# Moving one token-list product, its copy, and one modulation unit to other places in the order of work

## The diff under test

TensorE computes the token list of pair 1 (`chosen_tokens(0, ...)`) behind `picked_tokens` instead of ahead of it. VectorE copies that list out (`listed(0, 1, 2)`) two instructions earlier, ahead of the last reduction and the write of `plan`. One modulation unit of layer 1, with its two weight slabs and its row copy on ScalarE, moves from the third projection step of layer 1 to the end of the mixture of experts of layer 0.

```diff
--- before.py
+++ after.py
@@ -370,7 +370,7 @@
             prefetch(0, 4 + s)
         add_ada(1)
         moe_at = [len(slabs)]
-        add_ada(4)
+        add_ada(5)
         rest_at = len(slabs)
         add_ada(6)
         for s in range(8, 12):
@@ -380,7 +380,7 @@
             elif s == 9:
                 add_ada(4)
             elif s == 10:
-                add_ada(4)
+                add_ada(3)
         h0_at = len(slabs)
         for s in range(8):
             add("x", b_in, 8 + s)
@@ -712,8 +712,8 @@
 
                 ada_fill(1)
                 ring_banks[0], next_bank[0] = 8, 16
+                picked_tokens()
                 chosen_tokens(0, (1,), 4)
-                picked_tokens()
                 chosen_tokens(1, range(2, NPAIR), 3)
                 n_used[0] = 0
                 def landed_slabs(kind, places, half):
@@ -840,7 +840,7 @@
                 ring_banks[0], next_bank[0] = 5, 0
                 gate_rows(2 * l + 1)
                 if l == 0:
-                    ada_fill(4)
+                    ada_fill(5)
                 for t in range(NT):
                     pe.wait_ge(sem("weighted"), l + 1)
                     pe.wait_ge(sem(f"gathered{t}"), 32 * (l + 1))
@@ -1113,7 +1113,7 @@
                 elif i == 1:
                     ada_fill(4)
                 elif i == 2:
-                    ada_fill(4)
+                    ada_fill(3)
                     ada_turn()
                 elif i == 3:
                     columns()
@@ -1712,18 +1712,18 @@
             norm(0)
             moe(0, 28)
             rows_kept(1)
-            for s in range(29, 33):
+            for s in range(29, 34):
                 ada_row(s)
             squared(1, 0)
             squared(1, 1)
             modulated(1, 0)
             squared(1, 2)
-            ada_row(33)
+            ada_row(34)
             modulated(1, 1)
-            for s in range(34, 36):
+            for s in range(35, 37):
                 ada_row(s)
             modulated(1, 2)
-            for s in range(36, 39):
+            for s in range(37, 40):
                 ada_row(s)
 
             ac(a_neg[:, :], a_log[:, :], ACT.Exp).then_inc(sem("dt_a"), 1)
@@ -1761,10 +1761,10 @@
                     ac(b_u[:, 0:TP], b_acs[:, 0:TP], ACT.Exp, bias=acs_end, scale=-1.0).then_inc(sem("row_exps"), 1)
                     ac(b_es[:, TP:T], b_acs[:, TP:T], ACT.Exp).then_inc(sem("row_exps"), 1)
                 if c == 5:
-                    for s in range(43, 47):
+                    for s in range(44, 47):
                         ada_row(s)
                 if c == 2:
-                    for s in range(39, 43):
+                    for s in range(40, 44):
                         ada_row(s)
                     b_silu(0)
                 if c > 1:
@@ -2264,10 +2264,10 @@
                                       in1=bc(slot_no[:, 0:FREE], FREE), op=ALU.is_equal))
                 link(ve.tensor_tensor(out=m_tmp[0:1, 0], in0=m_q[0:1],
                                       in1=m_e64[0:1, FIXED:].unsqueeze(1).to_broadcast([1, FREE, FREE]), op=ALU.mult))
+                listed(0, 1, 2)
                 link(ve.tensor_reduce(m_top[0:1, :], m_tmp[0:1, 0], X, ALU.add))
                 ve.tensor_scalar(plan[0:1, ORDER:ORDER + FREE], m_top[0:1, :], 1.0 / CAP, None,
                                  ALU.mult).then_inc(sem("planned"), 1)
-                listed(0, 1, 2)
                 for t in range(NT):
                     ins = ve.tensor_tensor(out=m_tmp[:, t], in0=m_q,
                                            in1=m_p1[:, t, FIXED:].unsqueeze(1).to_broadcast([P, FREE, FREE]), op=ALU.mult)
```

## What the kernel has to compute

```python
mp = (jax.nn.silu(c_ctx) @ ada_w[i] + ada_b[i]).reshape(6, D_MODEL)
ms = (jax.nn.silu(c) @ ada_w[i] + ada_b[i]).reshape(-1, 6, 1, D_MODEL)
...
glog = (h @ w_rg + b_rg).astype(jnp.float32)
gp, gi = lax.top_k(jax.nn.softmax(glog, axis=-1), 1)
oh_g = jax.nn.one_hot(gi[..., 0], MOE_GROUPS, dtype=jnp.float32)
elog = (jnp.einsum('bld,gde->blge', h, w_re) + b_re).astype(jnp.float32)
elog_sel = jnp.einsum('blge,blg->ble', elog, oh_g)
ev, ei = lax.top_k(elog_sel, TOP_K_E)
ew = jax.nn.softmax(ev, axis=-1) * gp
...
a = jax.nn.silu(jnp.einsum('bld,gedf->blgef', h, w_gate)) * jnp.einsum('bld,gedf->blgef', h, w_up)
return jnp.einsum('blgef,gefd->bld', a * combine[..., None], w_down)
```

## The kernel as it stood

| what | value |
|---|---|
| time, median of 3 (lowest to highest) | 1400.14 us (1397.49 to 1415.68) |
| profiled execution, its own time | 1397.49 us |
| its span | 1395.7 us |
| TensorE matmul busy | 1263.1 us (90%) |
| VectorE busy | 526.4 us (38%) |
| ScalarE busy | 352.2 us (25%) |
| DMA moved | 287.10 MB, mean 206 GB/s |

### Profiler output for the unedited kernel

How to read it: one execution, slowest core, us unless ns; L and a number is a source line. 1 busy time by engine, 2 the same in 40 slices (tenths; PEclk the granted TensorE clock), 3 DMA queues, 4 the chain that set the end, 5 groups by cost and what they waited for, 6 DMA issues and landing times.

```text
span 1395.7 us, 15980 instructions
## 1 busy us (share of the span) xinstructions
PE 1263.1 (90%) x5974; PEld 687.4 (49%) x5974; DVE 526.4 (38%) x1263; ACT 352.2 (25%) x763; POOL 159.2 (11%) x222
## 2 busy tenths in 40 slices
PE   6999998999999999897779999999999999899573
PEld 3555555554566444643224555555666544644221
DVE  0344336432222122721013446557887222541014
ACT  1322332221310011211014132233555310311011
POOL 5000210000000000004003101003233000002201
PEclk9999997999999999899898999999999999899797
DMA  9566203337354552599949473234444266399934
GB/s 375 211 227 234 83 0 133 109 121 248 112 212 152 179 181 75 225 418 421 402 170 360 152 303 113 77 98 139 149 134 138 76 274 253 126 400 421 420 154 152
DMA packets 75416, 287.10 MB, mean 206 GB/s; under 512 B 7644, under 2 KB 18140, under 8 KB 61388
## 3 DMA queue, kind: packets, MB, share of 16 engines
q1 hardware_dynamic: 53472, 233.07, 44.5%
q10 hardware_dynamic: 17468, 37.67, 7.6%
q0 software_dynamic: 4400, 15.35, 2.8%
HBM read 258.16 MB, written 27.90 MB: 205 GB/s over the span
## 4 chain that ended last, share of the span: by engine, by line
PE 73%; DMA 9%; DVE 9%; issue 5%; ACT 3%; SPq 1%; ACTq 0%; POOL 0%; DVEq 0%; POOLq 0%
PE bank L586 21%; PE bank L608 12%; PE bank L747 7%; DMA arena<-in_moe_gu 4%; PE bank L959 4%; PE bank L767 3%; PE bank L559 3%; DMA ring<-in_ada_w 3%; PE bank L1155 3%; DVE arena L2478 2%; PE bank L995 2%; PE bank L890 1%; PE bank L987 1%; PE bank L850 1%; PE bank L546 1%
## 5 line engine op out<-in xcount | busy, mean ns | idle before, releaser
L586 PE MATMUL bank<-hT,ring 128*128 128x384 f32 x896 | 300.9, 494 | 3.8 <-ACT hT L1514 1.7
L586 PEld LDWEIGHTS bank<-hT,ring 128*128 128x128 f32 x896 | 169.9, 193 | 122.5 <-issue 13.6
L608 PE MATMUL bank<-ring,arena 128*128 128x512 f32 (+1 forms) x512 | 173.4, 605 | 2.1 <-DVE arena L2086 2.1
L747 PE MATMUL bank<-arena,hT 128*64 128x512 f32 x416 | 105.8, 628 | 35.8 <-DMA arena<-in_moe_gu 24.3
L608 PEld LDWEIGHTS bank<-ring,arena 128*128 128x128 f32 (+1 forms) x512 | 72.6, 194 | 92.9 <-issue 86.8
L1920 DVE SCALAR_TENSOR_TENSOR arena<-arena,par 128x388 f32<-128x388 f32 x160 | 99.8, 624 | 5.6
L1155 PE MATMUL bank<-hT,ring 128*128 128x384 f32 x256 | 97.2, 505 | 0.2 <-ACT arena L1528 0.2
L747 PEld LDWEIGHTS bank<-arena,hT 128*64 128x64 f32 x416 | 37.1, 144 | 92.9 <-issue 87.3
L559 PE MATMUL bank<-ring,csil 128*32 128x256 f32 x768 | 64.3, 450 | 20.0 <-DMA ring<-in_ada_w 12.4
L1461 POOL TENSOR_TENSOR arena<-arena 128x192 f32<-128x192 f32 x64 | 43.0, 702 | 240.0 <-PE bank L1188 156.6
L959 PE MATMUL bank<-ring,arena 128*128 128x512 f32 x128 | 58.9, 620 | 0.9 <-ACT arena L1591 0.9
(11 more groups left out here) (412 smaller groups left out, 1625.3 us busy)
## 6 DMA issues: line engine op xcount, KB each, us to landing
arena<-in_moe_gu SPq DMA_DIRECT2D x56, 1024.0 KB, 14.6
ring<-in_ada_w SPq DMA_DIRECT2D x96, 512.0 KB, 5.7
arena<-in_moe_dn SPq DMA_DIRECT2D x28, 1024.0 KB, 11.9
ring<-in_b_w_in SPq DMA_DIRECT2D x40, 512.0 KB, 4.2
ring<-in_a_w_in SPq DMA_DIRECT2D x32, 512.0 KB, 3.6
ring<-in_moe_gu SPq DMA_DIRECT2D x12, 1024.0 KB, 14.1
arena<-acs_rows ACTq DMA_DIRECT2D x32, 384.0 KB, 3.6
yg<-arena ACTq DMA_DIRECT2D x18, 512.0 KB, 8.4
```

What stands on the lines that cost most here:

```text
L586: last = mm(keys[j][1][:, 0:T], w[:, k, P * j:P * j + P], hT[:, 4 * half + k, :], start=half == 0 and k == 0, stop=half == 1 and k == 3, s ...
L608: last = mm(keys[t][1][p:p + tokens.shape[1], :], tokens, w[:, j, :], start=k == 0, stop=k == KE - 1, skip_group_check=True)
L747: last = mm(ps[CAP * u:CAP * u + CAP, :], m_hg[:, q % 2, P * k + CAP * u:P * k + CAP * u + CAP], v3(w[u][1], 4)[:, j, :], start=k == 0, st ...
```

## Forecast, written ahead of the run

The prediction took TensorE, VectorE and expert weight loading to hang on one another, their joint lateness carried to each expert stage's end. Its terms, 4.0 + 4.8 - 1.5 = 7.3 us over the kernel before, gave 1407 us, range 1400 to 1414.

## Timing with the edit

Slower: a run takes 0.76% more time than it did.

Over 20 runs of each the kernel went from a median of 1406.68 us (1397.34 to 1419.52) to 1417.99 us (1406.73 to 1428.30). The ratio is 1.0076 with a 95% interval of 1.0046 to 1.0104, which on 1406.7 us is 10.7 us more (6.5 to 14.6). The kernel became slower, by under 2%.

What follows compares the result with a forecast made beforehand.

Steps and rivals of the forecast that it cites:

- VectorE's wait: Start of layer 0's experts: VectorE idles some 6 us for pair 1's list, with plan and selections behind it.
- the late weights: Expert stage, layer 0: the plan comes 6 us later, and with it the streamed weights; no separate term in the sum.
- the first expert matmul's delay: Start of each expert stage: first expert matmul 4.0 us later in layer 0, about 4.8 us in layer 1.
- the moved unit: Modulation unit moved to the end of layer 0's experts: 1.5 us gained in all, after its costs and savings.
- the prefetch: Loading ahead that the unit's later start allows; counted within the 1.5 us gain, without a size of its own.
- the cost at the new place: End of layer 0's experts: combining matmuls delayed by 1.93 and some 0.9 us of turn.
- The saving: Unit's old place, layer 1's third projection step: about 2.6 us saved, with two waits for slabs.
- The other side: Expert stages, held by their weight stream, absorb both delays, leaving the unit's gain: about 1397 us; no separate chance given.

Runs made afterwards that it cites:

- TensorE's order alone: Against the kernel before, TensorE picks before making pair 1's list; VectorE's copy stays behind the plan, ahead of the selections; unit unmoved; ratio 1.0028 (1.0001 to 1.0056).

## Looking back

### Why the prediction was wrong

The forecast was 1407 us, with 1400 to 1414 as its range, out of three terms: 4.0 and 4.8 us lost in the two expert stages by VectorE waiting for a list, and 1.5 us won by moving the modulation unit. The kernel measured 1417.99 us, outside the range. It became slower mainly because VectorE's copy of pair 1's token list, moved up, waits for TensorE's picking and holds back the write of the plan and the selections: the two list moves alone cost 8.9 of the 10.7 us.

- **The base.** The sum of 7.3 us was set on 1400.14 us, the median of three runs. Over 20 runs the kernel before has 1406.68 us, so 6.5 us of the 11 us between forecast and measurement are in the base. The change itself cost 10.7 us (6.5 to 14.6) where 7.3 were forecast.
- **The main cause, VectorE's wait, was seen.** The copy of pair 1's list now waits for 8 us of picking matmuls on TensorE, and VectorE takes its instructions in order: it stands idle for 6.16 us in layer 0 (some 6 were forecast), with the plan and the selections behind it. The Trainium skill states this order, in Perfetto Trace Analysis, section Tensor Engine Instruction: "ACT/DVE/GPSIMD are strict FIFO". The 6.16 us agree. With both list moves alone the kernel was 1.0063 times as long (1.0037 to 1.0090), 8.9 us, where 8.8 were forecast. With TensorE's new order kept and the copy put behind the selections, where nothing waits for it, the ratio was 1.0002 (0.9974 to 1.0031): the loss was gone.
- **How the wait reaches the end was told by one of two ways.** The forecast named the late weights, but its sum took the first expert matmul's delay alone, 4.0 us in layer 0 and 4.8 in layer 1; it measured 3.5 and 4.3 (4.6 to 4.8 in layer 0 against the two kernels that moved only the unit). The delayed plan does as much by itself. With the plan alone written late, and the first expert matmul where it was, the kernel was 1.0067 times as long (1.0037 to 1.0097), 9.4 us. The stage is held by its weight stream: 94 us at 411 GB/s from the first streamed load to the seventh of eight expert pairs, where TensorE waits 12.54 us for a load before the change and 11.68 after. A late plan starts the stream late. Late selections free its slots late: with the plan in time and only the selections late, the fifth load came 15.23 us behind the first, against 11.65 before, and the kernel was 1.0028 times as long (1.0001 to 1.0056). The two overlap: together they cost no more than the plan alone. That 8.8 us came out so close to 8.9 is therefore in part luck.
- **The step that failed is the moved unit.** It was to cost 1.93 and some 0.9 us ahead of the combining matmuls (which add up the experts' results), save 2.6 us at its old place, and leave 1.5 us won with the prefetch. Moved alone it lost 5.1 us (2.0 to 8.2). The term that was mis-sized is the cost at the new place: the combining starts 21.89 us behind the gate rows, the matmuls that open this stretch, in the full change and 23.74 with the unit moved alone, against 17.36 before, so 4.5 to 6.4 us and not 2.8. No wait for its slabs was counted, as the last unit of before had none. But the DMA engines are full in that stretch, at 410 to 414 GB/s, with the slabs of the units and six gathers; the unit's 1 MB is 2.5 us more of it at that rate, and TensorE waited 1.39 us for its second slab in the full change. The saving was over-sized as well: the shortened fill took 8.05 us for 8.94, since the three units that are left also wait for slabs. The prefetch had to bring some 1.7 us for the sum to come out, and no measured row stood behind it; from the start of the combining to the first projection of layer 1 it was 28.02 and 28.34 us with the unit moved ahead, against 28.83 to 31.67 in the five kernels that left it in place, so 0.5 to 3.7 us may have come back. With the unit computed behind the combining, the combining started 4.5 us earlier than with the unit ahead, but the time (1.0014, 0.9978 to 1.0049) does not say whether any of that is kept.
- **The clock, which the forecast left out.** The time of one kernel falls by about 1.0 us for each 0.001 of its mean granted clock, and that mean was 0.939 over the runs with the list moves alone and 0.940 with the unit alone, against 0.943 before. By a straight line through the runs, an estimate, the whole change costs 6.7 us at equal clock (5.8 to 7.7), the list moves 6.2 (5.1 to 7.4), the late selections alone 5.1 (3.9 to 6.2), the late plan alone 6.8 (5.6 to 8.0) and the unit alone 1.2 (0.2 to 2.3). So the unit's delays come to 1.2 us, still a loss and not 1.5 us won, and the larger part of its 5.1 us goes with a lower clock. Whether moving the unit lowers the clock, and how, is not shown.
- **The other side.** The strongest counter-case, that the weight stream absorbs both delays, had the right bottleneck and the wrong sign: the stream starts with the plan, so what delays the plan delays the stream.

The two parts measured alone, 8.9 and 5.1 us, make 14.0, above the 10.7 of both together but inside its interval. At equal clock 6.2 and 1.2 make 7.4, against 6.7.

### What to carry to other kernels

Before an instruction that waits is moved up on an engine that works in order, look at what stands behind it: here a copy nobody needed soon held back the write that starts 94 us of weight loads. In a stage that its transfers fill, as this one at 411 GB/s, a late start of the stream can reach the end even where the first compute is on time: here 7.4 us at the start left 5.9 at the seventh pair. Work that looks free under a wait for the DMA engines may not be, when it brings its own transfers: here it lost 5.1 us where 1.5 were to be won. And before effects under 1% are added to a base, the base needs more than three runs, and a look at the granted clock of each: here three gave a median 6.5 us too low.

### What the runs showed of the hardware that was not expected

The same 64 matmuls of the overflow experts (L815) took 7.08 us before and 8.75 after, with the same work ahead of them: the granted clock was 1.00 from 705.1 to 712.2 us before and 0.81 from 717.7 to 726.5 us after, so that a part of the second stretch ran at 1.2 instead of 2.4 GHz. The step that holds them, from the turn of the overflow tokens to the turn of their activations, takes 11.9 us in both layers of the three profiled kernels in which VectorE's selections wait for TensorE's picking (the full change, both list moves alone, TensorE's order alone), and 10.2 to 10.4 us in both layers of the five others. That is 1.7 us a layer, more than 100 us behind the moved instructions. What sets it was not tried.

One kernel's time follows its granted clock from run to run: after ran from 1406.73 us at a mean clock of 0.947 to 1427.16 us at 0.932, a spread of 1.5%, twice the effect that was to be measured. Around a line of time against clock the runs of one kernel scatter by only 1.0 to 1.8 us (standard deviation), so that at equal clock 12 runs tell differences of some 2 us here.
